# The MLP's up product with the hi and lo halves of the activations side by side, and stage starts with half of the features

## What was changed

`hT_hi` and `hT_lo` become the two halves of one tile, so that the high weights of an up unit multiply both in one product of 512 columns; the low weights then multiply the high half alone, 256 columns. The high and the low products of a unit stand in two runs of eight. The result of `hi x lo` lands in its own half of the bank ("crossed"), and VectorE adds it. The results are emptied after two units and not after four, so the bank pairs and the semaphores count in halves of a group. Of the three steps behind the products ScalarE copies the crossed half out and rounds the square to its high part, VectorE sums, takes ReLU and square in one operation, and makes the low part.

At five stage starts (three MLPs, two mixers) TensorE begins with the first half of the features of the first unit, then transposes the second half of x, then goes on with the first half of the features of the second unit, and then does the second halves of both. `spread_rs` and `keep_rsB` come one unit later.

```diff
-        hT = [sb("hT_hi", [P, KT, S], F32R), sb("hT_lo", [P, KT, S], F32R)]
+        hTw = sb("hT", [P, KT, 2 * S], F32R)
+        hT = [hTw[:, :, 0:S], hTw[:, :, S:2 * S]]
...
-        relu = c3(att[:, 0:2048], a=2)
-        sqr = turned
+        crossed = att[:, 0:1024].rearrange("p (a b c) -> p a b c", a=2, b=2)
+        summed = att[:, 1024:2048].rearrange("p (a b c) -> p a b c", a=2, b=2)
+        sqr = turned.rearrange("p (a b c) -> p a b c", a=2, b=2)
...
-                    pairs += [((n, g), ("evac", evac_no[n] + g + 1)) for g in range(NG)]
+                    pairs += [((n, h), ("m_sum", HALVES * int(n[3:]) + h + 1)) for h in range(HALVES)]
...
+            def first_two(i, jobs):
+
+                outs = []
+                for no, (name, k) in enumerate(jobs):
+                    j = JOBS[name]
+                    if k == 0:
+                        j["bank"] = pair_free(name)
+                    outs.append((j["u0"] + k, ps[:, j["bank"] + k // 2, (k % 2) * S:(k % 2 + 1) * S], k == 0))
+                for kts in (range(0, KT // 2), range(KT // 2, KT)):
+                    for no, (u, o, opens) in enumerate(outs):
+                        if kts.start == 0 and no == 1:
+                            turn_x(2 * i, 1)
+                        pe.wait_ge(sem("lo_done"), u + 1)
+                        for kt in kts:
+                            if no == 0 and kt % 2 == 0:
+
+                                pe.wait_ge(sem("n_lo"), 8 * i + kt // 2 + 1)
+                            a, b = wsl(u, kt * P, (kt + 1) * P), h_all(kt)
+                            pe.matmul(o, a[0], b[0], start=opens and kt == 0, stop=kt == KT - 1, skip_group_check=True)
+                            pe.matmul(o, a[0], b[1], start=False, stop=kt == KT - 1, skip_group_check=True)
+                            m = pe.matmul(o, a[1], b[0], start=False, stop=kt == KT - 1, skip_group_check=True)
+                        if kts.start:
+                            m.then_inc(sem("used"), 1)
...
-            turn_x(1, 1)
...
+                def up_first(u):
+
+                    b = pair_free((f"mlp{i}", 0))
+                    for kts in (range(0, KT // 2), range(KT // 2, KT)):
+                        for k in range(2):
+                            if kts.start == 0 and k == 1:
+                                turn_x(2 * i + 1, 1)
+                            o, slot = ps[:, b + k, :], (u + k) % RING
+                            pe.wait_ge(sem("hi_done"), u + k + 1)
+                            for kt in kts:
+                                if k == 0 and kt % 2 == 0:
+
+                                    pe.wait_ge(sem("n_lo"), 4 * (2 * i + 1) + kt // 2 + 1)
+                                pe.matmul(o, whi[:, slot, kt * P:(kt + 1) * P], hTw[:, kt, :], start=kt == 0, stop=False)
+                            pe.wait_ge(sem("lo_done"), u + k + 1)
+                            for kt in kts:
+                                m = pe.matmul(o[:, 0:S], wlo[:, slot, kt * P:(kt + 1) * P], hT[0][:, kt, :],
+                                              start=False, stop=kt == KT - 1)
+                            if kts.start:
+                                m.then_inc(sem("used"), 1)
+
                 def up(g, u, r=0):
 
-                    if g < 2:
-                        b = pair_free((f"mlp{i}", g))
-                    else:
-
-                        pe.wait_ge(sem("evac"), r * 2 + (evac_no[f"mlp{i}"] + g - 1))
-                        b = 2 * ((pair_of[f"mlp{i}"] + g) % 2)
+                    if g == 0:
+                        up_first(u)
+                    for k in range(2 if g == 0 else 0, 4):
+                        half = 2 * g + k // 2
+                        if half < 2:
+                            if k % 2 == 0:
+                                b = pair_free((f"mlp{i}", half))
+                        elif k % 2 == 0:
+
+                            pe.wait_ge(sem("m_sum"), r * 4 + (HALVES * i + half - 1))
+                            b = 2 * ((pair_of[f"mlp{i}"] + half) % 2)
+                        o, slot = ps[:, b + k % 2, :], (u + k) % RING
+                        pe.wait_ge(sem("hi_done"), r * 16 + (u + k + 1))
+                        for kt in range(KT):
+                            pe.matmul(o, whi[:, slot, kt * P:(kt + 1) * P], hTw[:, kt, :], start=kt == 0, stop=False)
+                        pe.wait_ge(sem("lo_done"), r * 16 + (u + k + 1))
+                        for kt in range(KT):
+                            m = pe.matmul(o[:, 0:S], wlo[:, slot, kt * P:(kt + 1) * P], hT[0][:, kt, :],
+                                          start=False, stop=kt == KT - 1)
+                        m.then_inc(sem("used"), 1)
+
+                def down(g, u, r=0):
+
                     for k in range(4):
-                        pe.wait_ge(sem("lo_done"), r * 16 + (u + k + 1))
-                        o = ps[:, b + k // 2, (k % 2) * S:(k % 2 + 1) * S]
-                        for kt in range(KT):
-                            if g == 0 and k == 0 and kt % 2 == 0:
-
-                                pe.wait_ge(sem("n_lo"), 4 * (2 * i + 1) + kt // 2 + 1)
-                            m = three(o, wsl(u + k, kt * P, (kt + 1) * P), h_all(kt), kt == 0, kt == KT - 1)
-                        m.then_inc(sem("used"), 1)
-
-                def down(g, u, r=0):
-
-                    pe.wait_ge(sem("m_lo"), r * 2 + (NG * i + g + 1))
-                    for k in range(4):
+                        if k < 2:
+
+                            pe.wait_ge(sem("m_lo"), r * 4 + (HALVES * i + 2 * g + k + 1))
...
-                if i < 2:
-                    turn_x(2 * i + 2, 1)
...
-                unit(name, k, h_all, 2 if u == 0 else None, lambda: steps(steps_ab, u, 0))
+                if u == 0:
+                    first_two(1, seq[0:2])
+                if u >= 2:
+                    unit(name, k, h_all, lambda: steps(steps_ab, u, 0))
                 steps(steps_ab, u, 1)
-                if u == 1:
+                if u == 2:
...
 
-                def up(g, u, r=0):
-
-                    v = relu[:, g % 2, :]
-                    b = 2 * ((pair_of[f"mlp{i}"] + g) % 2)
-                    act.wait_ge(sem("used"), r * 16 + (u + 4))
+                def up_crossed(half, u, r=0):
+
+                    b = 2 * ((pair_of[f"mlp{i}"] + half) % 2)
+                    act.wait_ge(sem("used"), r * 16 + u)
+                    if half >= 2:
+
+                        act.wait_ge(sem("m_sum"), r * 4 + (HALVES * i + half - 1))
+                    act.activation(crossed[:, half % 2, :, :], ps[:, b:b + 2, S:2 * S],
+                                   ACT.Copy).then_inc(sem("m_cross"), 1)
+
+                def up_hi(half, r=0):
+
+                    g, j = divmod(half, 2)
+                    act.wait_ge(sem("m_sq"), r * 4 + (HALVES * i + half + 1))
                     if g >= 2:
 
-                        act.wait_ge(sem("m_sq"), r * 2 + (NG * i + g - 1))
-                    act.activation(v, ps[:, b:b + 2, :].rearrange("p a b -> p (a b)"), ACT.Relu).then_inc(sem("evac"), 1)
-                    act.wait_ge(sem("evac"), r * 2 + (evac_no[f"mlp{i}"] + g + 1))
-                    if g >= 2:
-
                         act.wait_ge(sem("used"), r * 16 + (base + 8 * (g - 1) + 4))
-                    act.activation(Y[0][:, g % 2, :, :], c3(v, a=4), ACT.Square).then_inc(sem("m_hi"), 1)
+                    act.activation(Y[0][:, g % 2, 2 * j:2 * j + 2, :], sqr[:, half % 2, :, :],
+                                   ACT.Copy).then_inc(sem("m_hi"), 1)
 
                 def group(g, r=0):
                     for k in range(8 * g - 4, 8 * g + 4):
                         hi(base + k + LEAD, r)
-                        if k == 8 * g - 1:
-                            up(g, base + 8 * g - 4, r)
+                        if g == 1 and k == 4:
+                            up_crossed(1, base + 4)
+                        if g == 1 and k == 5:
+                            up_hi(1)
+                        if k in (8 * g - 2, 8 * g):
+                            j = (k - 8 * g + 2) // 2
+                            up_crossed(2 * g + j, base + 8 * g - 2 + 2 * j, r)
+                        if k in (8 * g - 1, 8 * g + 1):
+                            up_hi(2 * g + (k - 8 * g + 1) // 2, r)
 
                 for k in range(4):
                     hi(base + k + LEAD)
-                up(0, base)
+                    if k == 2:
+                        up_crossed(0, base + 2)
+                    if k == 3:
+                        up_hi(0)
...
 
-                def up(g, r=0):
-
-                    v = relu[:, g % 2, :]
-                    dve.wait_ge(sem("evac"), r * 2 + (evac_no[f"mlp{i}"] + g + 1))
-                    if g >= 1:
-
-                        dve.wait_ge(sem("m_lo"), r * 2 + (NG * i + g))
-                    dve.tensor_tensor(sqr, v, v, ALU.mult).then_inc(sem("m_sq"), 1)
-                    dve.wait_ge(sem("m_sq"), r * 2 + (NG * i + g + 1))
```

(62 more changed lines are left out.)

## What the kernel has to compute

```python
D_MODEL = 1024
SEQ = 256
D_FF = 4 * D_MODEL

def squared_relu_mlp(h, w_up, w_down):
    return jnp.square(jax.nn.relu(h @ w_up)) @ w_down

# first block (DEPTH = 1)
        x = x + mixed @ w_out[l]
        h = _rmsnorm(x, ln_mlp_g[l])
        x = x + jnp.square(jax.nn.relu(h @ w_mlp_up[l])) @ w_mlp_down[l]

# second block (DEPTH_2 = 2)
    for layer in range(DEPTH_2):
        h = rmsnorm(x, norm_mix[layer])
        ...
            x = x + even_mixer(h, w_in_ab[e], b_forget[e], rel_bias[e], w_out_ab[e])
        ...
            x = x + odd_mixer(h, positions, w_in_cd[o], q_norm[o], kv_norm[o], w_uq[o], w_ukv[o], w_out_cd[o])
        x = x + squared_relu_mlp(rmsnorm(x, norm_mlp[layer]), w_up[layer], w_down[layer])
    return rmsnorm(x, norm_final)
```

## Baseline

| what | value |
|---|---|
| time, median of 3 runs | 1084.3 us (1084.07 to 1084.55) |
| the profiled execution's own time | 1084.23 us |
| its span in the profile | 1082.4 us |
| TensorE matmuls (PE) busy | 1050.9 us, 97%, 6652 instructions |
| TensorE weight loads (PEld) busy | 922.0 us, 85% |
| VectorE (DVE) busy | 683.3 us, 63% |
| ScalarE (ACT) busy | 569.2 us, 53% |
| DMA | 185.43 MB, mean 171 GB/s |
| granted TensorE clock | 0.998 |

### Profiler output for the unedited kernel

One profiled execution on the slowest core, in us unless ns is written; L12 is line 12 of the kernel. 1 busy time (PEld: TensorE's weight loads), 2 busy tenths in 40 slices (PEclk: granted clock), 3 DMA queues, 4 the chain that ended last, 5 costly groups with the idle time before them and its releaser, 6 DMA issues.

```text
span 1082.4 us, 17793 instructions
## 1 busy us (share of the span) xinstructions
PE 1050.9 (97%) x6652; PEld 922.0 (85%) x6652; DVE 683.3 (63%) x1054; ACT 569.2 (53%) x807; POOL 10.3 (1%) x15
## 2 busy tenths in 40 slices
PE   6999999999999999999999999999999999999996
PEld 4998777887899999898777999999898779899995
DVE  5797896766564565578666655455667666655453
ACT  5644744765554544453555544454568656544441
POOL 0000001000000000000000000000000000000000
PEclk9999999999999999999999999999999999999999
DMA  7854434556456457546333565545454335466531
GB/s 278 268 176 142 144 124 137 174 171 206 160 204 190 160 184 247 190 144 207 122 113 118 196 208 200 191 158 181 166 178 140 134 117 176 169 222 209 185 128 39
DMA packets 53658, 185.43 MB, mean 171 GB/s; under 512 B 5840, under 2 KB 9184, under 8 KB 53600
## 3 DMA queue, kind: packets, MB, share of 16 engines
q1 hardware_dynamic: 52544, 183.58, 51.0%
q10 hardware_dynamic: 1056, 1.06, 0.3%
HBM read 183.55 MB, written 1.07 MB: 171 GB/s over the span
## 4 chain that ended last, share of the span: by engine, by line
PE 78%; DVE 12%; ACT 5%; issue 3%; DMA 2%; SPq 0%; DVEq 0%; ACTq 0%
PE ps L410 24%; PE ps L412 24%; PE ps L411 24%; DVE wlo L1385 4%; PE ps L479 2%; ACT whi L961 2%; DMA raw<-stream 2%; ACT arena L1022 1%; DVE arena L1454 1%; PE ps L552 1%; PE ps L528 1%; PE ps L603 1%; DVE arena L1508 1%; DVE hT_lo L1405 1%; DVE stat L1507 0%
## 5 line engine op out<-in xcount | busy, mean ns | idle before, releaser
L1385 DVE TENSOR_TENSOR wlo<-raw,whi 128x1024 fp32r<-128x1024 f32 x339 | 405.7, 1221 | 188.1 <-ACT whi L961 187.0
L961 ACT ACTIVATE whi<-raw 128x1024 fp32r<-128x1024 f32 x339 | 348.5, 1053 | 189.0 <-PE ps L412 127.6
L410 PE MATMUL ps<-hT_hi,whi 128*128 128x256 f32 x1152 | 328.9, 286 | 0.1
L411 PE MATMUL ps<-hT_lo,whi 128*128 128x256 f32 x1152 | 325.8, 283 | 0.0
L412 PE MATMUL ps<-hT_hi,wlo 128*128 128x256 f32 x1152 | 325.8, 283 | 0.0
L410 PEld LDWEIGHTS ps<-hT_hi,whi 128*128 128x128 f32 x1152 | 220.7, 192 | 2.9 <-DVE hT_lo L1405 1.1
L411 PEld LDWEIGHTS ps<-hT_lo,whi 128*128 128x128 f32 x1152 | 220.9, 192 | 0.7
L412 PEld LDWEIGHTS ps<-hT_hi,wlo 128*128 128x128 f32 x1152 | 220.8, 192 | 0.0
L410 PE MATMUL ps<-whi,y_hi 128*128 128x512 f32 (+1 forms) x540 | 213.9, 396 | 0.5 <-DVE y_lo L1544 0.5
L412 PE MATMUL ps<-whi,y_lo 128*128 128x512 f32 (+1 forms) x540 | 209.9, 389 | 0.0
L411 PE MATMUL ps<-wlo,y_hi 128*128 128x512 f32 (+1 forms) x540 | 209.8, 389 | 0.0
(11 more groups left out here) (212 smaller groups left out, 727.8 us busy)
## 6 DMA issues: line engine op xcount, KB each, us to landing
raw<-stream SPq DMA_DIRECT2D x339, 512.0 KB, 4.1
x<-x_in SPq DMA_DIRECT2D x2, 512.0 KB, 3.9
arena<-scratch ACTq DMA_DIRECT2D x1, 1024.0 KB, 11.3
arena<-rb SPq DMA_DIRECT2D x1, 1024.0 KB, 6.4
bm<-decay SPq DMA_DIRECT2D x1, 1024.0 KB, 6.4
out<-x SPq DMA_DIRECT2D x4, 256.0 KB, 2.1
cst<-const SPq DMA_DIRECT2D x1, 906.0 KB, 10.7
arena<-gfin SPq DMA_DIRECT2D x1, 512.0 KB, 7.2
```

The costliest lines, as they stand in the source:

```text
L410: pe.matmul(o, a[0], b[0], start=start, stop=False)
L411: pe.matmul(o, a[0], b[1], start=False, stop=False)
L961: act.activation(whi[:, u % RING, :], raw[:, u % RAW, :], ACT.Copy).then_inc(sem("hi_done"), 1)
L1385: dve.tensor_tensor(wlo[:, u % RING, :], raw[:, u % RAW, :], whi[:, u % RING, :].bitcast(F32), ALU.subtract).then_inc(sem("lo_done"), 1)
```

## Measured

The edit saved 1.1% of the run time.

The changed kernel takes 1072.5 us (four runs, 1071.98 to 1072.96) against 1084.3 us: 0.9891 of the time before, 95% interval 0.9876 to 0.9907, all of it below 1. That is 11.8 us less; the forecast was 14.5 us less, 1069.8 us, with a range of 1065.5 to 1076.

The account below looks back on a forecast made before the run. The prediction took TensorE as the bound in the three MLPs, busy all the time. From 1084.3 us it took 10 us for the up part and 4.5 us for the stage starts: 1069.8 us, range 1065.5 to 1076.

Parts of the forecast that it names:

- The up term: MLP up part: 768 groups of three narrow products become one wide and one narrow, 7.7 to 11.5 us less, taken as 10.
- The stage-start term: Five stage starts: twelve products moved ahead of the transposes cover the waiting, about 0.9 us each, 4 to 5 us in all.
- What is added is off the path: MLPs: VectorE gets a third pass over each group, about 1.2 us in 22 us, off the path.
- The sentence that ScalarE works as long as before: MLPs: ScalarE's working time was to stay as before, 40.93 us in the 90 us stretch.
- The strongest case for the other side: MLP groups: longer chain queues behind weight splits, holds TensorE 1 us or more in each of 24, about 1095 us; slower 0.04.

## Afterwards

### Why the prediction was right, and where it was 2.7 us off

**The main cause: one product less for each k-tile of the MLP up part.** The prediction said that TensorE bounds the MLPs, that 768 groups of three 256-column products (3 x 120 ns) would become one of 512 and one of 256 columns (225 + 120 ns), and that this lies wholly on the path. The changed kernel takes 1072.5 us against 1084.3 us, and 8.8 of the 11.8 us are this: a group of four up units went from 11.512 to 11.146 us, 24 times. The columns streamed are the same; a 256-column product takes 120 ns and a 512-column one 227 ns, so each has about 13 ns over its columns at the 2.4 GHz level (106.7 and 213.3 ns), and one of the three is saved. When the wide product was issued as two narrow ones into the same places in 90 of the 96 up units, with all the rest of the change kept, a group took 11.51 us again and the kernel 1080.6 us. So neither the new layout nor the emptying in halves has a share. Every product has a weight load of its own, so the 13 ns are those of a product together with its load; no run tells the two apart.

**The up term was put at 10 us and measured 8.8 us.** The step that was mis-sized is the cost of a product, taken from long stretches of one width (the trace before has only one change to wide in a group of 48 down and 96 up products). The change alternates runs of eight. After each change from narrow to wide five wide products take longer, 27 ns in all (233, 236, 228, 233, 231 ns from start to next start and not 227), and the first narrow product behind a wide run takes 7 ns less. With a pair of units issued as 16 wide and then 16 narrow products, two changes less in a group, the group took 40 ns less and the kernel 1071.3 us. With wide and narrow alternating by k-tile a group took 144 ns more, the down part behind it 36 ns more, and the kernel 1076.0 us; a change behind a single narrow product is cheaper than one behind a run. Three new changes in a group are about 60 ns, 1.4 us in 24 groups. Why the wide products take longer after narrow ones is not shown by any run; it was only shown that the loss grows with the number of changes.

The rest of this term was right, in part by luck. The prediction took 225 ns for a wide product from 581 products in 90 us, a count that takes in two that began before the stretch; whole groups give 227 ns. By 225 ns the term would have been 11.5 us and by a rounded 230 ns 7.7 us; it took 10 us, between the two. By 227 ns the term is 10.2 us, and the changes of width take 1.4 us of it.

**The stage-start term was put at 4.5 us and measured 2.9 us.** The prediction gave each of the five starts 0.9 us, of which 0.7 us ahead of the transposes and 0.2 us behind them (0.27 us by the start times that it read). The two mixers gained 0.79 us each: the gap ahead of the transposes is gone, one behind them is still there (0.29 us). The three MLPs gained 0.48, 0.44 and 0.44 us. What the prediction missed is that the two parts of the change meet here. A run of four wide products asks for a new k-tile every 0.23 us, three narrow ones ask every 0.36 us, and the low halves of the last four k-tiles come from VectorE no sooner: it begins them 1.5 to 1.6 us after the first transpose both with wide and with narrow products. The chain of runs shows it: with the new starts alone and narrow products an MLP start had 1.15 to 1.21 us of transposes and waiting (2.0 us before), with both parts 1.5 us, with the wide product and the old order of the starts 2.8 us. With wide and narrow alternating at the MLP starts it fell to 1.3 us, and the time of the kernel to 1072.1 us, which is within the spread of its runs; so this last step is shown by the trace alone.

**So the parts do not add as the prediction added them.** The wide product alone gave 6.4 us (1077.5 us), the starts alone 3.6 us (1080.3 us), together 10.0 us; both at once gave 11.8 us. Where the second half of x is transposed right after the old stage, the wide product costs the three MLP starts 2.5 us; with the new order of the starts it costs them about 1.0 us. That the sum of 14.5 us was still within 2.7 us of the truth is no proof that each step of it held: both of its terms were too large, and it had no term for the place where they meet.

**What is added is off the path, as said, though it is more than said.** VectorE has per group three passes of two halves, 0.69 us each, 4.1 us, against two passes of 1.23 us, 2.5 us: 1.7 us more and not 1.2. The sentence that ScalarE works as long as before was wrong by a little: 44.23 instead of 40.93 us in a stretch of 90 us. Neither costs time, for TensorE stays busy 90.00 of 90 us and waits nowhere in the steady MLP. The strongest case for the other side, a chain of copy, sum, square and split that holds TensorE 1 us in each group (about 1095 us), did not come: none of the lines of the steady up part is among TensorE's waits.

### What to carry to other kernels

Where TensorE is busy to the end and two products share their weights, one wide product for two narrow ones is worth the fixed part of one product and its weight load (13 ns here, 768 times), if the other engines have room for adding the halves afterwards. Count the changes of width too, and keep runs of one width long. Where operands are still being made, at the start of a stage, a run of wide products asks for them faster than they come: measure such a start with the order of products that it will have, and do not add gains that act in the same place.

### What the runs showed of the hardware that was not expected

**The fixed part of a product shows at the high clock only.** In the changed kernel TensorE pauses 2.0 us in the first mixer, and then the granted clock falls to 1.2 GHz for 3.4 us (busy time by engine of that stretch; the clock is the third number from the end):

```profile
88.00:90.00 2.00, 1.19 (x9) 1.07 (x10) 0.72 (x6) 1.21 (x5) 0.00 (x0) 0.91 0.34 78
90.00:92.00 2.00, 2.00 (x11) 2.00 (x11) 1.35 (x2) 0.62 (x1) 0.00 (x0) 0.50 0.46 184
```

The timeline of TensorE in the second of them:

```profile
91.01 0.41 PE L410 MATMUL ps<-hT,whi 128*128 128x256 f32 x1
91.23 0.41 PE L411 MATMUL ps<-hT,whi 128*128 128x256 f32 x1
91.44 0.41 PE L412 MATMUL ps<-hT,wlo 128*128 128x256 f32 x1
```

There the same 256-column product comes every 213 ns, which is 256 columns at 1.2 GHz and nothing over; at 2.4 GHz it is 120 ns, 13 ns over. No 512-column product ran at the lower clock there. The Trainium skill, TensorE: Matmul & The Clock Gate, section "Wait — 56ns, not 53.3ns?", states this form: the distance is the columns over the clock when cold, and a fixed part, 2.5 ns there, shows only when warm. The trace agrees with that form and not with the size, which is 13 ns here, where each product is float32r and loads its own weights; no run shows which of the two makes the difference. The same page of the Trainium skill, section "Back-to-back issue gap", gives about 131 ns a product for 512 columns in a stream of loads and products; here no 512-column product of a steady run came under 226 ns, and the measurement decides.

**The fall of the clock is a matter of the run, not of the change.** The pause of 2.0 us is in the kernel before too, at 87 to 89 us, and its profile has no fall there; of the seven profiles of changed kernels five have it there (the change itself, the wide product alone, the starts alone, the two narrow ones, the runs of 16) and two have none. Single executions of the kernel before have mean granted clocks from 0.995 to 0.998, which fits a fall in some of them; the profiled one has 0.998. In the changed kernel it set TensorE back by 1.3 us at 92 us, counted from the end of the pause and against the two profiles without a fall. At 128 us only 0.2 us of it was left: in the last 10 us before that TensorE waited 0.5 us for ScalarE, and 1.2 us in a profile without a fall. The 0.2 us are still there at 274 us. So its share in the 2.7 us is 0.2 us at most.
